# Five matmuls per k instead of six in three feed-forwards, and another order of the attention steps in the even mixer

**Profile.** How to read it: one execution, slowest core, us unless ns; L and a number is a source line. 1 busy time by engine, 2 the same in 40 slices (tenths; PEclk the granted TensorE clock), 3 DMA queues, 4 the chain that set the end, 5 groups by cost and what they waited for, 6 DMA issues and landing times.

```text
span 1961.5 us, 33854 instructions
## 1 busy us (share of the span) xinstructions
PE 1929.6 (98%) x13972; PEld 1826.5 (93%) x13972; DVE 899.1 (46%) x1138; ACT 597.4 (30%) x810; POOL 60.8 (3%) x70
## 2 busy tenths in 40 slices
PE   9999999999899999999999999999999999999997
PEld 9999999998799999999999999999998888888885
DVE  6444443346655444433354444333556654444333
ACT  5222222234333222222232222222423332223221
POOL 0000000000000000000000000000023000000002
PEclk9999999998999999999999999999999999999998
DMA  7333323331122222223322223233222233332331
GB/s 201 100 95 86 89 84 89 94 124 55 54 76 89 94 86 92 87 83 95 94 87 95 87 86 92 82 94 98 95 65 62 79 97 96 96 96 83 97 88 43
DMA packets 54297, 175.71 MB, mean 90 GB/s; under 512 B 6676, under 2 KB 10036, under 8 KB 54232
## 3 DMA queue, kind: packets, MB, share of 16 engines
q1 hardware_dynamic: 54088, 174.75, 29.5%
q10 hardware_dynamic: 144, 0.03, 0.0%
HBM read 171.35 MB, written 3.41 MB: 89 GB/s over the span
## 4 chain that ended last, share of the span: by engine, by line
PE 95%; DVE 3%; ACT 1%; DMA 0%; SPq 0%; issue 0%; DVEq 0%; ACTq 0%
PE psum L1086 92%; DVE wl L717 1%; ACT wh L390 1%; DMA rb_sb<-in_rel_bias 0%; PE psum L1114 0%; PE psum L1349 0%; ACT probs L528 0%; PE psum L1233 0%; DVE x L1075 0%; PE psum L1234 0%; PE psum L1359 0%; SPq L312 0%; PE psum L1360 0%; PE psum L1361 0%; PE psum L1345 0%
## 5 line engine op out<-in xcount | busy, mean ns | idle before, releaser
L1086 PE MATMUL psum<-xh,wh 128*128 128x264 f32 (+1 forms) x3024 | 700.5, 302 | 1.8 <-DVE xl L734 1.7
L1086 PE MATMUL psum<-xl,wh 128*128 128x264 f32 (+1 forms) x3024 | 698.1, 301 | 0.0
L1086 PE MATMUL psum<-xh,wl 128*128 128x264 f32 (+1 forms) x3024 | 696.5, 301 | 0.0
L390 ACT ACTIVATE wh<-raw 128x1024 fp32r<-128x1024 f32 x254 | 269.1, 1060 | 873.5 <-PE psum L1086 866.0
L717 DVE TENSOR_TENSOR wl<-raw,wh 128x1024 fp32r<-128x1024 f32 x326 | 403.8, 1239 | 259.5 <-ACT wh L450 155.6
L1086 PEld LDWEIGHTS psum<-xh,wh 128*128 128x128 f32 x3024 | 486.1, 189 | 22.6 <-issue 2.1
L1086 PEld LDWEIGHTS psum<-xl,wh 128*128 128x128 f32 x3024 | 484.4, 189 | 18.4 <-issue 0.5
L1086 PEld LDWEIGHTS psum<-xh,wl 128*128 128x128 f32 x3024 | 483.8, 189 | 17.7
L1086 PE MATMUL psum<-hh,wh 128*128 128x264 f32 (+1 forms) x1424 | 335.3, 303 | 1.5 <-DVE hl L901 1.5
L1086 PE MATMUL psum<-hh,wl 128*128 128x264 f32 (+1 forms) x1424 | 334.9, 303 | 0.0
L1086 PE MATMUL psum<-hl,wh 128*128 128x264 f32 (+1 forms) x1424 | 334.8, 303 | 0.0
(11 more groups left out here) (213 smaller groups left out, 649.9 us busy)
## 6 DMA issues: line engine op xcount, KB each, us to landing
raw<-in_w_gate_up SPq DMA_DIRECT2D x175, 512.0 KB, 3.6
raw<-in_w_down SPq DMA_DIRECT2D x64, 448.0 KB, 3.3
raw<-in_w_down SPq DMA_DIRECT2D x32, 512.0 KB, 3.5
raw<-in_od_in SPq DMA_DIRECT2D x21, 512.0 KB, 3.6
raw<-in_ev_in SPq DMA_DIRECT2D x18, 512.0 KB, 3.7
raw<-in_ev_out SPq DMA_DIRECT2D x8, 512.0 KB, 3.6
raw<-in_od_out SPq DMA_DIRECT2D x8, 512.0 KB, 3.6
x<-in_x_t SPq DMA_DIRECT2D x8, 264.0 KB, 5.3
```

What stands on the lines that cost most here:

```text
L390: act.activation(wh[:, slot, :], raw[:, slot, :], ACT.Copy).then_inc(wh_ready, 1)
L1086: last = pe.matmul(dst, weights[:, slot, w], moving[:, k, tok], start=start and p == 0, stop=stop and p == 2)
```

**Timings so far.**

| | before |
|---|---|
| median of 3 runs | 1960.36 us (1959.9 to 1960.83) |
| the profiled execution | 1963.28 us, span 1961.5 us |
| TensorE matmul busy | 1929.6 us (98%) |
| VectorE busy | 899.1 us (46%) |
| ScalarE busy | 597.4 us (30%) |
| chain that ended last | PE 95%, DVE 3%, ACT 1% |
| mean granted clock of TensorE | 0.993 |
| HBM | 89 GB/s over the span |

**Task.**

```python
h = h + 0.5 * swiglu(rmsnorm(h, g[0]), w_gate, w_up, w_down)    # 1024 -> 2816 -> 1024
h = h + mixer(rmsnorm(h, g[1]))                                 # layer 0 even, layer 1 odd
h = h + 0.5 * swiglu(rmsnorm(h, g[2]), ...)
...
def swiglu(h, w_gate, w_up, w_down):
    return (jax.nn.silu(h @ w_gate) * (h @ w_up)) @ w_down

def even_mixer(u, w_in, conv_w, sinks, w_out, rel_bias):
    a_x, a_b, a_c, q, k, v = split_cols(u @ w_in, ...)          # 2304 columns
    y_a = short_conv(a_x, a_b, a_c, conv_w)                     # a_b * conv3(a_c * a_x)
    y_b = window_attention(q, k, v, sinks, rel_bias)            # 8 heads, 2 kv heads, window 128
    return jnp.concatenate([y_a, y_b], axis=-1) @ w_out
```

**Modification.** In feed-forwards 0 to 2 the tokens are cut into 272 in front and 256 behind, and high and low parts lie in one tensor, so that one matmul of 512 columns moves high and low of the back tokens under the high weights. High-by-low of the back thereby gets PSUM columns of its own, which VectorE adds. In the even mixer the values are computed in the middle of a chunk (before k = 4), the transposes go ahead of the scores, and ScalarE and VectorE take their steps in another order. The two feed-forward helpers use the spare buffers 1 and 2.

```diff
-        xh = sb("xh", [P, KT, L], F32R)
-        xl = sb("xl", [P, KT, L], F32R)
+        xs = sb("xs", [P, 2, KT, L], F32R)
...
-        hh = nc.alloc_sbuf_tensor_at("hh", [P, FT, L], F32R, offset=hidden_at)
-        hl = nc.alloc_sbuf_tensor_at("hl", [P, FT, L], F32R, offset=hidden_at + FT * row)
+        hs = nc.alloc_sbuf_tensor_at("hs", [P, 2, FT, L], F32R, offset=hidden_at)
...
+        def front(slot):
+            return psum[:, 2 * slot, 0:FRONT]
+        def back(slot, part):
+            return psum[:, 2 * slot + 1, BACK * part:BACK * (part + 1)]
...
+            def ffn_scaled(dst, slot, count, more, real):
+                if real:
+                    return scaled(dst[:, N_META:L], slot, True)
+                rest = spare[:, 1 + slot % 2, 0:BACK]
+                dve.tensor_tensor(dst[:, FRONT:L], back(slot, 0), rms[:, FRONT:L], ALU.mult)
+                dve.tensor_tensor(rest, back(slot, 1), rms[:, FRONT:L], ALU.mult).then_inc(back_scaled, 1)
+                dve.tensor_tensor(dst[:, 0:FRONT], front(slot), rms[:, 0:FRONT], ALU.mult)
+                dve.wait_ge(back_scaled, more + count)
+                return dve.tensor_tensor(dst[:, FRONT:L], dst[:, FRONT:L], rest, ALU.add)
+            def ffn_residual(m, slot, count, more):
+                xb, xa = x[:, m, FRONT:L], x[:, m, 0:FRONT]
+                dve.scalar_tensor_tensor(out=xb, in0=back(slot, 0), scalar=0.5, in1=xb,
+                                         op0=ALU.mult, op1=ALU.add).then_inc(back_added, 1)
+                dve.scalar_tensor_tensor(out=xa, in0=front(slot), scalar=0.5, in1=xa, op0=ALU.mult, op1=ALU.add)
+                dve.wait_ge(back_added, more + count)
+                return dve.scalar_tensor_tensor(out=xb, in0=back(slot, 1), scalar=0.5, in1=xb, op0=ALU.mult, op1=ALU.add)
...
+            def ffn_passes(acc_at, slot, col, both, k, start, stop):
+                w = slice(col * P, (col + 1) * P)
+                a, b = front(acc_at), slice(FRONT, L)
+                pe.matmul(a, wh[:, slot, w], both[:, 0, k, 0:FRONT], start=start, stop=False)
+                pe.matmul(a, wh[:, slot, w], both[:, 1, k, 0:FRONT], start=False, stop=False)
+                pe.matmul(psum[:, 2 * acc_at + 1, :].rearrange("p (h t) -> p h t", h=2), wh[:, slot, w],
+                          both[:, :, k, b], start=start, stop=False, skip_group_check=True)
+                pe.matmul(back(acc_at, 0), wl[:, slot, w], both[:, 0, k, b], start=False, stop=stop, skip_group_check=True)
+                return pe.matmul(a, wl[:, slot, w], both[:, 0, k, 0:FRONT], start=False, stop=stop)
...
 # TensorE, even mixer, tile s
-                from_x(CHUNK["ev_in"] + s, t, 1, first=s == 0)
+                from_x(CHUNK["ev_in"] + s, t, 1, first=s == 0, between=(lambda: values(s - 8)) if 8 <= s < 17 else None)
...
-                if 8 <= s < 17:
-                    values(s - 8)
+                if 7 <= s < 16:
+                    transpose_probs(s - 7)
                 if 5 <= s < 14:
                     scores(s - 5)
-                if 7 <= s < 16:
-                    transpose_probs(s - 7)
...
 # VectorE, even mixer, tile s (conv is now conv_taps and conv_gate)
+                if 8 <= s < 17:
+                    attention_low(s - 8)
+                if gated:
+                    conv_taps((s - 8) // 3)
                 dve.wait_ge(chunk_done, CHUNK["ev_in"] + s + 1)
                 scaled(two(dst_ev[s]), acc_slot(t)).then_inc(acc_free, 1)
+                if gated:
+                    conv_gate((s - 8) // 3)
+                if 5 <= s < 14:
+                    softmax_scores(s - 5)
                 next_low(CHUNK["ev_in"] + s)
...
-                if 8 <= s < 17:
-                    attention_low(s - 8)
                 if 6 <= s < 15:
                     softmax_probs(s - 6)
-                if 5 <= s < 14:
-                    softmax_scores(s - 5)
-                if s >= 8 and (s - 8) % 3 == 0:
-                    conv((s - 8) // 3)
...
 # ScalarE, even mixer, tile s: steps that came behind next_high
+                if 8 <= s < 17:
+                    attention_high(s - 8)
+                if 6 <= s < 15:
+                    exponents(s - 6)
                 next_high(CHUNK["ev_in"] + s)
...
                 if 7 <= s < 16:
+                    turned(s - 7)
```

More of the change, by code:

```diff
@@ L37 @@
 HALF = L // 2
+BACK = 256
+FRONT = L - BACK
 RING = 4
@@ L243, in trunk @@
         silu_ready, prod_ready, hh_ready, hl_ready = sem("silu_ready"), sem("prod_ready"), sem("hh_ready"), sem("hl_ready")
+        back_scaled, back_added = sem("back_scaled"), sem("back_added")
         diag_ready, rms_row = sem("diag_ready"), sem("rms_row")
@@ L397, in split_x @@
                 lo = N_META if real else 0
-                act.activation(xh[:, m, lo:L], x[:, m, lo:L], ACT.Copy, scale=gain(v, m)).then_inc(xh_ready, 1)
+                act.activation(xs[:, 0, m, lo:L], x[:, m, lo:L], ACT.Copy, scale=gain(v, m)).then_inc(xh_ready, 1)
             def square(v, m, real=False):
@@ L425, in up_step @@
                 act.wait_ge(prod_ready, i * 2 + (f + 1))
-                act.activation(hh[:, i * 2 + j, lo:L], up[:, lo:L], ACT.Copy).then_inc(hh_ready, 1)
+                act.activation(hs[:, 0, i * 2 + j, lo:L], up[:, lo:L], ACT.Copy).then_inc(hh_ready, 1)
             def down_step(q, v, j, i, last=False):
@@ L498, in _, with attention_high, exponents, turned @@
             ffn(0, 1)
+            def attention_high(i):
+                b, hh_i = GROUPS[i]
+                act.wait_ge(pv_done, i + 1)
+                if b is None:
+                    act.activation(hs[:, 0, 0:4, 0:N_META], psum[:, 6, 0:4 * N_META], ACT.Copy).then_inc(at_h, 1)
+                else:
+                    q0 = N_META + P * b
+                    act.activation(hs[:, 0, 2 * hh_i:2 * hh_i + 2, q0:q0 + P], psum[:, 6, 0:2 * P], ACT.Copy).then_inc(at_h, 1)
+            def exponents(i):
+                b, hh_i = GROUPS[i]
+                nq, nh = (N_META, 8) if b is None else (P, 4)
+                nk = sum(head_slot_keys(b)[:2])
+                act.wait_ge(top_ready, i + 1)
+                for e in range(nh):
+                    row_p = probs[0:nq, i % 3, e * nk:(e + 1) * nk]
+                    act.activation(row_p, row_p, ACT.Exp, bias=top[0:nq, i % 3, e:e + 1],
+                                   accum_out=total[0:nq, i % 3, e:e + 1])
+                act.activation(sink_e[0:nq, i % 3, 0:nh], sink_e[0:nq, i % 3, 0:nh], ACT.Exp).then_inc(exp_ready, 1)
+            def turned(i):
+                b, hh_i = GROUPS[i]
+                act.wait_ge(pt_done, i + 1)
+                if b is None:
+                    act.activation(pt_far[0:N_META, 0:P], psum[0:N_META, 7, 0:P], ACT.Copy).then_inc(pt_ready, 1)
+                else:
+                    far = N_META if b == 0 else 80
+                    act.activation(pt_far[0:far, :], psum[0:far, 7, :], ACT.Copy).then_inc(pt_ready, 1)
+                    act.activation(pt_near[:, :], psum[:, 6, :], ACT.Copy).then_inc(pt_ready, 1)
             for s in range(EV_TILES):
+                if 8 <= s < 17:
+                    attention_high(s - 8)
+                if 6 <= s < 15:
+                    exponents(s - 6)
                 next_high(CHUNK["ev_in"] + s)
@@ L543, in _ @@
                     act.wait_ge(conv_ready, j + 1)
-                    act.activation(hh[:, 4 + j, :], conv_b[:, :], ACT.Copy).then_inc(cv_h, 1)
+                    act.activation(hs[:, 0, 4 + j, :], conv_b[:, :], ACT.Copy).then_inc(cv_h, 1)
             for m in range(KT):
@@ L600, in _ @@
                     act.wait_ge(pool_done, g + 1)
-                    act.activation(hh[:, g, N_META:L], psum[:, POOL_BANK[g], :], ACT.Copy,
+                    act.activation(hs[:, 0, g, N_META:L], psum[:, POOL_BANK[g], :], ACT.Copy,
                                    scale=pools_sb[:, g:g + 1]).then_inc(po_h, 1)
@@ L607, in _ @@
                     act.wait_ge(yd_ready, h + 1)
-                    act.activation(hh[:, 4 + h, N_META:L], y_mem[:, N_META:L], ACT.Copy).then_inc(yd_h, 1)
+                    act.activation(hs[:, 0, 4 + h, N_META:L], y_mem[:, N_META:L], ACT.Copy).then_inc(yd_h, 1)
             for m in range(KT):
@@ L733, in low_x @@
                 dve.wait_ge(xh_ready, m + (KT * v + 1))
-                dve.scalar_tensor_tensor(out=xl[:, m, lo:L], in0=x[:, m, lo:L], scalar=gain(v, m),
-                                         in1=f32(xh[:, m, lo:L]), op0=ALU.mult, op1=ALU.subtract).then_inc(xl_ready, 1)
+                dve.scalar_tensor_tensor(out=xs[:, 1, m, lo:L], in0=x[:, m, lo:L], scalar=gain(v, m),
+                                         in1=f32(xs[:, 0, m, lo:L]), op0=ALU.mult, op1=ALU.subtract).then_inc(xl_ready, 1)
             def norm(v, slot, real=False):
@@ L764, in up_step @@
                     dve.wait_ge(hl_ready, i * 2 + f)
-                scaled(two(gate[:, :], real), slot, real).then_inc(acc_free, 1)
```

(61 more changed lines are left out.)

**Forecast.** The prediction took TensorE, busy for 98% of the span, to bound the kernel. Its sum was 1960.4 - 13 (feed-forwards) - 10 (transposes' wait) - 2 (clock) + 1 (VectorE) = 1936 us, range 1926 to 1948.

**After the run.** Faster: a run takes 1.2% less time than it did.

The changed kernel takes 1935.78 us (median of 4 runs, 1935.58 to 1936.26), against 1960.22 us before on the same chip: 24.4 us less, a ratio of 0.9875 with a 95% interval of 0.9858 to 0.9892.

The account below looks back on a forecast made before the run.

Parts of the forecast that it names:

- the feed-forwards: Feed-forwards 0 to 2: 13 us saved by five matmuls per k instead of six, less at most 1 us of VectorE delay.
- the mixer: Even mixer: 10 us from the transposes' wait and 2 us from the clock, 12 us together.
- A matmul less: Feed-forwards 0 to 2: same 1584 columns per k in five matmuls, 8.2 ns less per k, 13 us over 1584 k.
- the intercept: Line through 264- and 512-column matmul times in the feed-forwards: 0.433 ns a column plus 8.2 ns a matmul.
- The extra VectorE work: Feed-forwards: an estimated 0.8 us more per tile, hidden except for later last residuals, at most 1 us in all.
- The wait of the transposes: Even mixer: transposes wait 10.5 us in eight waits for the attention output's low half; 10 us taken as saved.
- the values in mid-chunk: Even mixer: with earlier ScalarE and VectorE reads, finishes the low half before the chunk ends; together 10 us.
- the earlier reads by ScalarE and VectorE: Even mixer: both take their results first, so with mid-chunk values the low half is done before chunk end; together 10 us.
- The clock: Even mixer: granted clock 0.91 and 0.96 in two 40 us stretches, about 5 us lost; 2 us estimated back.
- The way to a slower kernel: Feed-forwards: short matmul behind the 512-column one exposes its weight load, 12 ns more per k, about 1968 us; slower: chance 0.05.

**Why the prediction came out right, and which of its terms did not.**

The forecast was 1936 us and the kernel takes 1935.8 us. The mechanisms held in the main, but that the total is so near is luck: the feed-forwards were counted at 12 us net and gave 10.7, the mixer was counted at 12 us and gave 13.4 or more, and the two errors cancel.

**The main cause is two causes.** Of the 24.4 us, 10.7 to 11.6 come from one matmul less per k in three feed-forwards, and 13.4 to 14.2 from idle time of TensorE in the even mixer, together with the clock that this idle time cost. With the old mixer and the new feed-forwards the kernel took 1949.2 us against 1960.7; with the new mixer and the old feed-forwards 1946.5 us; with both 1935.8 us.

**A matmul less saves a fixed amount.** The prediction put a line through two lengths, 264 columns in 122.5 ns and 512 in 230 ns, and got 8.2 ns for a matmul with no columns, so 13 us for 1584 k. That fewer matmuls pay is right: when the 512-column matmul was cut into two of 256 with all else left alone, the whole gain of the feed-forwards was gone (1946.4 us). Whether it is the matmul itself or the weight load that goes with it was not tried. The size was off: that cut shows 6.6 and 6.9 ns a k, 10.6 us. The mis-sized step is the intercept, read from timeline rows rounded to 10 ns, with 0.230 us from six starts. Over the whole gate and up of feed-forward 3 before, one of the three passes starts like this (count, duration in ns, first and last start):

```profile
L1086 PE MATMUL psum<-xh,wl x336: 389/394/398, 1587.9 to 1820.8; 128*128 128x512 f32 x168
```

A 512-column matmul takes 232.9 / (335 x 3) = 0.2317 us, and the same line then has an intercept of 6.3 ns, 9.9 us in all: nearer, but the line is still only a rough price for the matmul less. Between the two kernels the saving is 9.2 ns a k in the gate and up projections but 2.1 ns in the down projection. The kernel with the 512-column matmul cut in two shows why: the new cut of the tokens and their new places by themselves take 2.6 ns off a k in gate and up and put 4.9 ns on one in down, and the matmul less is worth nearly the same in both. What in the new cut makes down slower is open.

By the Trainium skill, TensorE: Matmul & The Clock Gate, section "Back-to-back issue gap", the gap of one warm matmul in isolation is its columns / 2.4 plus about 2.5 ns; at small column counts that counts too little, as the weight load is left out, and at 512 columns too much. An estimate by that figure would be 1584 x 2.5 = 4 us for the feed-forwards. The traces here, where each matmul has a weight load of its own, show more: the matmul less is worth 6.6 to 6.9 ns, and 264 columns take 122.5 ns from start to start where the formula has 112.5. At 512 columns they do not agree with the page: 231.7 ns were measured where the formula has 215.8, so it counts too little there too.

**The extra VectorE work is off the path.** The prediction let at most 1 us of it show. The kernel with six matmuls on the new cut, which keeps all of that work, ends within 0.2 us of the one that has none of it. VectorE's busy time grew by 98 us without a trace in the end; a tile lasts 5.8 us, and its PSUM slot is used again only behind three other tiles.

**The wait of the transposes.** The prediction took 10 us of it. It vanished altogether, and so did two waits of 1.5 us each that the prediction did not count, one of the first values and one of the output projection for the convolution's low part. At full clock the mixer's stretch fell from 193.7 to 180.8 us, 12.9 us.

**What removed it was not quite what the prediction named first.** It named the values in mid-chunk, and beside them the earlier reads by ScalarE and VectorE. The second is what counts. With ScalarE and VectorE in the new order and TensorE in the old, the kernel took 1937.6 us, so all but 1.8 us of the gain; with TensorE in the new order and the two others in the old, it took 2001.3 us, slower than before the change. In the kernel before, one tile shows what held the transposes (L1233): the weight split on ScalarE (L390, 1.06 us) and on VectorE (L717, 1.23 us) stand ahead of the two reads of PSUM bank 6 (L518 and L885).

```profile
491.06 1.06 ACT L390 ACTIVATE wh<-raw 128x1024 fp32r<-128x1024 f32 x1 [1.77 <-PE psum L1086]
...
492.04 0.38 ACT L518 ACTIVATE hh<-psum 128x256 fp32r<-128x256 f32 x1
492.15 1.23 DVE L717 TENSOR_TENSOR wl<-raw,wh 128x1024 fp32r<-128x1024 f32 x1 [0.44 <-ACT wh L390]
493.30 0.42 DVE L885 TENSOR_TENSOR hl<-psum,hh 128x256 fp32r<-128x256 f32 x1
...
493.86 0.28 PE L1233 MATMUL psum<-ident,probs 128*80 128x128 f32 x1 [0.96 <-DVE hl L885]
```

The transposes ahead of the scores give nothing: with the scores ahead again the kernel took 1934.8 us.

**The clock.** The prediction counted 2 us back. In the profiled execution before, the granted clock was 0.87 over 40 us of the mixer, between full and the lower of its two levels (2.4 and 1.2 GHz), with TensorE idle for 4 us of them; after, it is 1.00 and TensorE is never idle there. What it is worth varies: the old mixer took 197.8 us in that execution and 193.7 us in another, whose clock was 1.00 with nearly the same idle time. In the medians the mixer gave 14.2 us with the old feed-forwards and 13.4 us with the new ones, against 12.9 us at full clock. That leaves 0.5 to 1.3 us for the clock, an inference, as the timed executions show only their mean clock.

**The way to a slower kernel did not open.** It had a short matmul behind the 512-column one fail to hide its weight load. The 256-column matmul behind it starts 0.23 us after the long one and the next follows in 0.12 us, no later than behind a matmul of 264 columns before.

**What to carry to other kernels.**

Where TensorE is the limit and its stream is dense, the number of matmuls counts beside the columns. Two products with the same weights that share one moving stream, in two halves of a PSUM bank, saved 6.6 to 6.9 ns a time here, and the addition left over cost nothing on an engine with slack. When an engine waits for a PSUM bank, look first at what its readers do ahead of the read: reordering them gave 11.6 of the mixer's 13.4 us here. Moving TensorE's work alone can lengthen the cycle among three engines, and its idle time is then paid twice, once as waits and once as clock. To price one change among several, cut that one back and keep the rest: the plain comparison of the two kernels had 9.2 and 2.1 ns a k for the same matmul less.

**What the runs showed of the hardware that was not expected.**

- A matmul less on the same columns, with its weight load, saved nearly the same in both loops, 6.6 ns in gate and up and 6.9 ns in down. The cut of the tokens and their places moved a k too, by -2.6 ns in one loop and +4.9 ns in the other; why is open.
- In the kernel with the new order on TensorE alone, 43.8 us of waits went with 23.6 us of lost clock. In the kernel with the old mixer and the new feed-forwards, 34.49 and 33.13 us busy out of 40 went with a clock of 1.00, and in the kernel before 35.80 us busy out of 40 went with 0.87. So nearly the same idle time cost one execution several us and another nothing.
- The stages repeat closely between executions and kernels: feed-forward 1 with six matmuls of 264 columns took 387.7 us whether the mixer before it was old or new, and with five 384.15 us in both cases.
